# Router of a mixture of experts: rank products moved ahead and made single-pass, counts apart, comparison by differences, half of the first gather put behind the first up steps

### Which function is being tuned?

```python
group_probs = softmax(t @ router_group_w + router_group_b)
g_idx, g_prob = argmax(group_probs), max(group_probs)
exp_logits = einsum("td,gde->tge", t, router_expert_w) + router_expert_b
sel_logits = take_along_axis(exp_logits, g_idx)          # the 8 experts of the token's group
top_logit, top_idx = top_k(sel_logits, 2)
top_w = softmax(top_logit) * g_prob
...
hid = silu(t @ w_gate[g, e]) * (t @ w_up[g, e]) * combine[:, g, e]
y = y + hid @ w_down[g, e]
```

### What was edited?

- The comparisons are made by differences: one subtraction `above` for each tile in place of `is_gt` and `is_equal`, and the comparison with 0 goes into the two combining instructions.
- `member` and copies of the two matrices (`strict_01`, `ones_01`, in the place of `xs_spill`) are of type float32r, so that the rank products need one pass instead of several. Two copies are added on DVE ahead of the layer norm's sums.
- On PE the rank products come ahead of all of `carry(0, ...)`, with one product of `keep_going` (products whose result nobody reads) less. The two products for the counts write bank 3, with a signal of their own.
- On DVE the seven instructions for the two best logits move from ahead of the rank to behind `select`. On ACT the exponential of `w2` moves behind the first gather's copies.
- The first gather makes only blocks 0 and 1 ahead of `up_quad(None, 0)`; blocks 2 and 3 stand between its steps 3 and 4.

```diff
@@ PE
-        keep_going(2, 3)
-        pe.wait_ge(S("router_dve"), 1)
-        carry(0, (0, 1))
+        keep_going(1, 3)
+        pe.wait_ge(S("turned_act"), 5)
         pe.wait_ge(S("router_dve"), 3)
-        mm(B[4][:, 0:32], C("strict"), of(0), start=True, stop=True)
...
+        mm(B[4][:, 0:32], strict_r, of(0), start=True, stop=True)
+        mm(B[4][:, 32:64], strict_r, of(1), start=True, stop=False)
+        mm(B[4][:, 32:64], ones_01, of(0), start=False, stop=True).then_inc(S("router_psum"), 1)
+        mm(B[3][:, 0:32], ones_01, of(0), start=True, stop=False)
+        mm(B[3][:, 0:32], ones_01, of(1), start=False, stop=True).then_inc(S("router_psum"), 1)
+        carry(0, range(4))
...
-            if q == 0 and s_ is None:
-                pe.wait_ge(S("router_dve"), 5)
...
             for k in range(KD):
+                if q == 0 and s_ is None and k == KD // 2:
+                    gather(None, 0, 0, P, blocks=(2, 3))
...
-                gather(None, 0, 0, P)
+                gather(None, 0, 0, P, blocks=(0, 1))
...
                 if q == 0 and s_ is None:
+                    pe.wait_ge(S("router_dve"), 4)
                     carry(1, range(4))
@@ ACT
-        sc.wait_ge(S("router_dve"), 4)
-        act(w2, w2, ACT.Exp).then_inc(S("router_act"), 1)
...
                 gather(None, 0, 0, P)
+                sc.wait_ge(S("router_dve"), 5)
+                act(w2, w2, ACT.Exp).then_inc(S("router_act"), 1)
@@ DVE
+        line(nc.vector.tensor_copy(strict_r, C("strict")))
+        line(nc.vector.tensor_copy(ones_01, C("ones")))
...
-            tt(pairs(larger)[:, i], other, own, ALU.is_gt)
-            last = tt(pairs(equal)[:, i], other, own, ALU.is_equal)
+            last = tt(pairs(above)[:, i], other, own, ALU.subtract)
...
-            last = tt(pairs(equal)[:, i], pairs(equal)[:, i], earlier, ALU.mult)
+            last = stt(pairs(equal)[:, i], pairs(above)[:, i], 0.0, earlier, ALU.is_equal, ALU.mult)
...
-        line(tt(larger, larger, equal, ALU.add))
+        line(stt(larger, above, 0.0, equal, ALU.is_gt, ALU.add))
...
         select(0, 0, 4)
         select(0, 4, 4)
+        dve.wait_ge(S("router_psum"), 3)
+        nc.vector.tensor_copy(counts, B[3][:, 0:32]).then_inc(S("router_dve"), 1)
+        for one_hot, top, place_ in ((oh1, top1, 0.0), (oh2, top2, 1.0)):
```

More of the change, by code:

```diff
@@ L257, in build @@
     xs_spill = cube(reg(KD * SPILL), KD)
+    strict_r, ones_01 = [parts(f"{n}_01", "arena", taken["arena"] - KD * SPILL + P * i, P) for i, n in enumerate(("strict", "ones"))]
+    member = parts("member", "arena", taken["arena"] - KD * SPILL + 2 * P, 2 * 32).rearrange("p (t g e) -> p t g e", t=2, g=NG)
     ysb = X1[:, 2, :]
@@ L265, in build @@
     sl, sl2, oh1, oh2, e8, cmb, both = [cube(reg(2 * NE), 2) for _ in range(7)]
-    picked, member, weight = [reg(2 * 32).rearrange("p (t g e) -> p t g e", t=2, g=NG) for _ in range(3)]
-    larger, equal = [cube(reg(2 * NE * NE), 2) for _ in range(2)]
+    picked, weight = [reg(2 * 32).rearrange("p (t g e) -> p t g e", t=2, g=NG) for _ in range(2)]
+    larger, equal, above = [cube(reg(2 * NE * NE), 2) for _ in range(3)]
     outside, rank, tmp = [cube(reg(2 * 32), 2) for _ in range(3)]
@@ L1158, in gathered, with gather @@
             pe.wait_ge(S(name), total(s_, GATHERS // 2, 2 * NG, n // 2 + 1))
-        def gather(s_, p, first=0, width=PAIR, shift=0):
+        def gather(s_, p, first=0, width=PAIR, shift=0, blocks=range(4)):
             pe.wait_ge(S("sel_made"), pair_made(s_, p) - (1 if width < PAIR and first == 0 else 0))
-            for b in range(4):
+            for b in blocks:
                 if b == 3:
@@ L2386, in _ @@
         last.then_inc(S("router_dve"), 1)
[L2387 to L2392, removed]
         dve.wait_ge(S("router_dve"), 3)
-        line(ts(outside, member.rearrange("p t g e -> p t (g e)"), -1024.0, 1024.0, ALU.mult, ALU.add))
+        line(ts(outside, f32(member.rearrange("p t g e -> p t (g e)")), -1024.0, 1024.0, ALU.mult, ALU.add))
         dve.wait_ge(S("router_psum"), 2)
@@ L2414, in _ @@
         select(0, 4, 4)
-        nc.vector.tensor_copy(counts, B[4][:, 64:96]).then_inc(S("router_dve"), 1)
-        dve.wait_ge(S("router_dve"), 5)
+        dve.wait_ge(S("router_psum"), 3)
+        nc.vector.tensor_copy(counts, B[3][:, 0:32]).then_inc(S("router_dve"), 1)
+        for one_hot, top, place_ in ((oh1, top1, 0.0), (oh2, top2, 1.0)):
+            line(ts(one_hot, sl2, place_, None, ALU.is_equal))
+            line(tt(e8, one_hot, sl, ALU.mult))
+            line(red(top, e8, AX.X, ALU.add))
+        line(tt(w2, top2, top1, ALU.subtract))
+        dve.nop().then_inc(S("router_dve"), 1)
+        dve.wait_ge(S("router_dve"), 4)
         def gathered(s_, n, dst, bk, k0, apart, first=0):
```

### What does the profiler show before the change?

The page is one execution under the profiler, slowest core; times in us unless marked ns, Lnnn a source line. Parts: engine busy times, 40 slices in busy tenths (PEclk is TensorE's granted clock), DMA queues, the critical chain, the costliest instruction groups (busy, mean ns, idle before and its releaser), DMA issues.

```text
span 996.0 us, 14248 instructions
## 1 busy us (share of the span) xinstructions
PE 941.0 (94%) x5875; PEld 730.5 (73%) x5875; DVE 571.9 (57%) x906; ACT 388.9 (39%) x525; POOL 32.6 (3%) x50
## 2 busy tenths in 40 slices
PE   8999999999998999379989999999999999999997
PEld 7998886776875435143568888888888898888885
DVE  5886665995673102010186577665666776666564
ACT  4556414772352111010165555333433454433441
POOL 1410100011000000000000000000000000000000
PEclk9999999999999999798999999999999999999999
DMA  9843600447599999999996424444553445554421
GB/s 323 252 169 115 230 27 1 168 170 307 213 390 391 420 419 419 419 420 420 387 337 219 168 86 158 175 175 170 204 212 130 168 170 177 213 201 168 171 81 43
DMA packets 67562, 226.31 MB, mean 227 GB/s; under 512 B 4128, under 2 KB 5440, under 8 KB 55856
## 3 DMA queue, kind: packets, MB, share of 16 engines
q1 hardware_dynamic: 65648, 220.17, 58.6%
q0 software_dynamic: 1632, 5.26, 1.6%
q10 hardware_dynamic: 224, 0.07, 0.0%
HBM read 224.44 MB, written 1.05 MB: 226 GB/s over the span
## 4 chain that ended last, share of the span: by engine, by line
PE 80%; DVE 8%; DMA 7%; ACT 2%; issue 2%; SPq 0%; ACTq 0%; DVEq 0%
PE bank L1500 16%; PE bank L1489 11%; PE bank L1490 6%; PE bank L1206 5%; PE bank L752 5%; DMA arena<-in_expert_w_up 4%; PE bank L1354 4%; PE bank L1074 2%; PE bank L765 2%; PE bank L1116 2%; PE bank L1416 2%; DMA ring<-in_expert_w_up 2%; PE bank L1358 2%; PE bank L1169 2%; PE bank L797 1%
## 5 line engine op out<-in xcount | busy, mean ns | idle before, releaser
L2606 DVE TENSOR_TENSOR w_lo<-ring,w_hi 128x2048 fp32r<-128x2048 f32 x76 | 170.5, 2287 | 75.8 <-ACT w_hi L1848 75.7
L1848 ACT ACTIVATE w_hi<-ring 128x2048 fp32r<-128x2048 f32 x76 | 141.3, 1915 | 94.6 <-PE bank L1500 86.3
L1489 PE MATMUL bank<-xT_lo_hi,w_hi 128*128 128x512 f32 x480 | 170.0, 398 | 0.0
L1490 PE MATMUL bank<-xT_lo_hi,w_lo 128*128 128x256 f32 x480 | 134.8, 281 | 0.0
L1489 PEld LDWEIGHTS bank<-xT_lo_hi,w_hi 128*128 128x128 f32 x480 | 90.2, 188 | 22.2
L1500 PE MATMUL bank<-w_hi,hidden_hi 128*128 128x512 f32 x256 | 100.0, 391 | 0.0
L1500 PE MATMUL bank<-w_hi,hidden_lo 128*128 128x512 f32 x256 | 99.8, 390 | 0.0
L1500 PE MATMUL bank<-w_lo,hidden_hi 128*128 128x512 f32 x256 | 99.7, 389 | 0.0
L1490 PEld LDWEIGHTS bank<-xT_lo_hi,w_lo 128*128 128x128 f32 x480 | 90.6, 189 | 0.5
L1206 PE MATMUL bank<-ring,arena 128*32 128x512 f32 x256 | 54.2, 636 | 19.7 <-DMA arena<-in_expert_w_up 19.7
L1946 ACT ACTIVATE arena<-bank 128x256 f32<-128x256 f32 x64 | 21.1, 382 | 110.0 <-PE bank L1490 106.2
(11 more groups left out here) (584 smaller groups left out, 1717.7 us busy)
## 6 DMA issues: line engine op xcount, KB each, us to landing
ring<-in_mlp_w_up SPq DMA_DIRECT2D x32, 1024.0 KB, 6.8
ring<-in_mlp_w_down SPq DMA_DIRECT2D x32, 1024.0 KB, 6.1
ring<-in_w_in SPq DMA_DIRECT2D x22, 1024.0 KB, 8.0
ring<-in_expert_w_gate SPq DMA_DIRECT2D x15, 1024.0 KB, 12.5
ring<-in_expert_w_up SPq DMA_DIRECT2D x15, 1024.0 KB, 14.6
ring<-in_expert_w_down SPq DMA_DIRECT2D x14, 1024.0 KB, 18.6
arena<-in_expert_w_down SPq DMA_DIRECT2D x12, 1024.0 KB, 21.5
ring<-in_attn_w_qkv SPq DMA_DIRECT2D x12, 1024.0 KB, 11.9
```

The lines of the kernel that those rows point to most:

```text
L1489: mm(cube(B[4 + c], 2), w_hi[:, at], both_parts(k), start=(k == 0), stop=False)
L1490: last = mm(B[4 + c][:, 0:SEQ], w_lo[:, at], xTH[:, k, 0:SEQ], start=False, stop=(k == KD - 1))
L1848: act(whi[:, n % 2, half], slot(u)[:, half], ACT.Copy).then_inc(S("split_hi"), 1)
L2606: tt(wlo[:, u % SLOTS, half], slot(u)[:, half], f32(whi[:, n % 2, half]), ALU.subtract).then_inc(S("split_lo"), 1)
```

### What were the times without the change?

| | us |
|---|---|
| time, median of 3 runs | 995.81 (995.02 to 997.83) |
| the profiled execution, its own time | 998.08 |
| its span in the profile | 996.0, so 2.08 lie around it |
| PE busy | 941.0 (94%) |
| DVE busy | 571.9 (57%) |
| ACT busy | 388.9 (39%) |
| share of the chain that ended last | PE 80%, DVE 8%, DMA 7%, ACT 2% |

### Faster or slower?

The edit hardly moved the run time (+0.37%).

| | before | after |
|---|---|---|
| time, median (range), 6 runs each on one chip | 995.41 us (993.01 to 997.83) | 998.88 us (998.66 to 999.95) |
| ratio, 95% interval | | 1.0037 (1.0026 to 1.0047) |
| the profiled execution: time, span | 998.08, 996.0 | 998.66, 996.6 |

The change makes the kernel 0.37% slower, 3.5 us. The forecast was +2.4 us. The time lies inside the range, and just past the bound of 0.3%, to which the prediction gave 0.28.

What follows compares the result with a forecast made beforehand. Loads bound the stage from 305 us; only the gap at 292 to 305 could be won. PE late 2.8 + 2.0 = 4.8, less 2.4 absorbed, gives +2.4: 995.81 + 2.4 = 998.2 us, range 994.8 to 1000.6.

Steps and rivals of the forecast that it cites:

- one us after the value: Sign to look for: SP reads `ovi` at 296.0, one us after its value is written.
- 0.13 and a quarter of 0.55: Chance of slower by over 0.3%: all of the slower rival plus a quarter of the main case, given as 0.28.
- The clock's fall: PE's idling of 3.9 us before the down quad halves its clock; costs 2.0 us (0 to 2.8); case's chance 0.55.
- what the queue absorbs: At the load of 373.59, 2.4 of PE's 4.8 us lateness are absorbed, so loads are 2.4 us late.
- The load of 373.59: Full-size expert load landing soonest after issue, 7.5 us; with nothing ahead 1 MB takes 5.1; it sets the absorbed lateness.
- PE's wait that was to end near 421.4: Sign to look for: PE's wait for loads that ended at 418.98 now ends near 421.4.
- (a): Behind the half loads, SP reads `ovi` 0.95 us later and the queue runs empty; later loads 1.0 us late (0 to 1.0).
- (b): Down quad begins at 306.4 instead of 303.62, 2.8 us late; with the clock's price PE is 4.8 us late.
- The clock did not stay up: Rival: clock stays up, PE is 2.8 us late, 2.4 absorbed, (a) decides: +1.0, 996.8 us; chance 0.20.
- The slower rival: Clock stays at 1.2 GHz through the down quad and well into the next up quad: 999.0 to 999.8 us; chance 0.13.
- The faster rival: Queue's gaps close if DVE's chain costs under 1.9 us of slack: loads win 1.5 to 3.4, 992.4 to 994.3; chance 0.12.
- It does not do what it says: Rival: single-pass products and early rank bring nothing, as ACT's scaling ends at 283.11; part of the sum, no own chance.

Runs made afterwards that it cites:

- run 6: Run 4's kernel plus 18 unneeded DVE operations behind the copy of block 3, making PE late but not the counts; 999.86 us, ratio 1.0052.
- Run 2: The kernel before with only the first gather split (blocks 2 and 3 between up steps 3 and 4); 998.72 us, ratio 1.0039.
- run 8: run 7's kernel with the two casts into `ovi` another nine DVE operations later; 998.51 us, ratio 1.0029.
- run 3: The changed kernel plus four products nobody reads in PE's wait for the hidden activations, to keep the clock up; 997.57 us, ratio 1.0023.
- Run 4: The changed kernel with DVE's counts chain (`over` to two instructions behind `ovi`) moved between its copies of blocks 1 and 3; 993.74 us, ratio 0.9984.
- run 1: The changed kernel with all four blocks of the first gather ahead of the up quad again; 995.62 us, ratio 1.0002.
- run 7: The changed kernel with the whole first gather, and the two casts into `ovi` moved behind the first swap of places; 996.58 us, ratio 1.0020.
- run 9: The same kernel as run 7, run once more for another profiled execution; 996.90 us, ratio 1.0014.
- runs 5: run 1's kernel (whole gather) with Run 4's DVE order, counts chain between copies of blocks 1 and 3; 994.84 us, ratio 1.0003.

### Why was the prediction right, and where its size was off?

**The path to the loss was as forecast, step by step.** Times of after on before's scale, with the forecast in brackets: gather 283.7 (283.9), up quad 285.8 (286.2), half loads 289.45 (289.9), block 3's copy 291.4 (291.6), `ovi` written 295.8 (295.95) and read at 295.8 (296.0), next load 299.4 (299.6), hidden activations 304.3 (304.45), down quad 306.7 (306.4). The clock falls in PE's wait, and the down quad takes 5.62 - 3.64 = 1.98 us more (2.0). The 1 MB load that was at 307.44 comes at 312.55, so PE is 5.1 us late (4.8). The gap in the loads comes some 2 us early, at 297.9 to 300.9 (300 to 302). Two slips of the prediction change nothing in this: its sign "one us after the value" goes against its own sum, in which `ovi` is read as soon as it is written, and 0.13 and a quarter of 0.55 add up to 0.27, not 0.28.

**The clock's fall was forecast on a ground that is too narrow.** The prediction took it from the length of waits (a fall after some 4 us, none in 2.51). The waits of 4.20 us here and 4.89 in run 6 fit that. But in other runs the clock fell behind waits of 1.55 to 1.87 us, and behind some waits of 1.55 it did not (last section): that this step came out right is in part luck.

**The step that was mis-sized is the one on what the queue absorbs**: "7.5 - 5.1 = 2.4 us of lateness are absorbed". In after PE is 5.1 us late at the first 1 MB load and the loads are 3.4 late at the end, so 1.7 to 1.8 are absorbed. Run 6, with another lateness and no gap behind the half loads, gives the same: 7.2 - 5.4 = 1.8. Run 2 gives 41.93 - 35.97 - (219.16 - 214.55) = 1.35. With 5.1 and 1.8 the sum would have been +3.3, and 3.5 was measured. The load of 373.59 did not decide alone, either. The queue ran dry first at the load issued at 311.67, which the prediction passed over because it had landed 8.8 us after its issue; it landed 4.7 us after it now (loads by issue: KB, us to landing):

```profile
ring<-in_expert_w_gate SPq DMA_DIRECT2D x1, 1024.0 KB, 4.7
```

Slack read as the difference of two landing times was too large here. A likely reason, not tested by itself, is that a load that finds the queue empty leaves a hole of its own. In run 6 the load issued at 312.73 finds an empty queue: up to 313.60 nothing moves yet, and up to 314.60 only 131 GB/s.

**PE's wait that was to end near 421.4 ended at 421.39**, but on before's scale that is 422.3, 3.3 us late and not 2.4: there the agreement is a coincidence of the two offsets.

**The terms (a) and (b).** That PE's lateness takes the place of the late read, and is not added to it, holds. In run 6, which has no late read, the loss is PE's lateness less 1.8. In after, which has both, the same 1.8 makes 5.1 - 1.8 = 3.3 of the 3.4 us, so that next to nothing is left for the late read to add. By the ratios run 6 (PE 7.2 late) costs 5.2 us, run 8 (next load 3.3 late) 2.9 and after 3.7. The price of (a) was too low: with the clock up, where (a) was to decide with 1.0, run 3 measured 2.3. Its next load is 0.8 us late, and its PE 2.7, of which 1.8 are absorbed; either gives about 0.9. Its own profile, at 996.55 some 1.0 us under its median, is 1.8 us late at the stage's end. What the rest is stays open.

**The rivals.** The clock did not stay up; by run 3 that would have saved about 1.3 us. The slower rival (999.0 to 999.8) came near the size with the wrong cause, since the clock's price was 2.0 and not 2.8. The faster rival named its condition, that DVE's chain be through before SP wants `ovi`. Run 4 makes that true and lands at 993.74, inside the 992.4 to 994.3 given for it. "It does not do what it says" holds for the router's part: the gather comes 1.2 us earlier in this trace, and run 1, which keeps that without the split, is no faster than before.

### What carries over to other kernels?

When work on one engine is split, look for the in-order engine behind it that now waits in the middle of its own list: the gain appears where the first half goes, the loss where the second half's consumer stands. Then move into that wait what does not need the second half; here 20 small instructions, moved past one copy, turned +3.7 us into -1.6 (by the ratios). When a bound queue is fed by places that an engine frees, read the slack of each load as the time by which its issue may come later until the bytes moved fall, and take less than the difference of two landing times: here 1.35 to 1.8 us, where that difference said 2.4.

### What did the runs show of the hardware that was not expected?

**The same kernel's clock falls at different places.** In runs 7 and 9, one kernel, the granted clock is at half in different stretches. First run 7, then run 9:

```profile
276.00:277.00 1.00, 1.00 (x7) 0.50 0.99 418
...
282.00:283.00 1.00, 1.00 (x12) 1.00 1.04 434
```

```profile
276.00:277.00 1.00, 1.00 (x9) 1.00 0.99 418
...
282.00:283.00 1.00, 1.00 (x6) 0.50 1.06 442
```

In run 7 the low stretch passes before the rank products; in run 9 it falls on `carry` and the gather, behind a wait of 1.55 us for `member`. The gather then takes 4.49 us instead of 3.74:

```profile
279.07 0.25 PE L1149 MATMUL bank<-member,strict 128*128 128x32 f32 x1 [1.55 <-DVE member L2386]
...
282.37 4.49 PE L1170 MATMUL bank<-arena,X 128*128 128x128 f32 x32
```

That makes the half loads 1.3 us later (20.95 against 19.60), as late as in before (20.88). It is the whole of what the early rank products win, and perhaps one reason why run 1's median shows no gain. In the profiles of before, of after and of runs 2 and 4 the low stretch lies early; in those of runs 5, 6 and 8 it lies on the gather; in those of runs 1 and 3 there is none, behind the same wait of 1.55 us for `member`. Whether the shortened `keep_going` ahead of the rank products brings this about was not tried.

**A second fall lies at the end of the stage.** Ahead of the last up quad PE makes 60 products that nobody reads (6.81 us) and then waits for a load. In runs 1, 4 and 9 that wait is 1.83, 1.87 and 1.68 us, the granted clock falls to half behind it, and the quad takes 8.70 us; in the other eight profiles the wait is 0.62 to 1.38 us, the clock stays up, and the quad takes 7.0. First run 9, then run 7:

```profile
477.97 0.59 PE L1205 MATMUL bank<-X_xT,arena 128*32 128x512 f32 x1 [1.68 <-DMA ring<-in_expert_w_up]
```

```profile
477.49 0.59 PE L1205 MATMUL bank<-X_xT,arena 128*32 128x512 f32 x1 [0.70 <-DMA ring<-in_expert_w_up]
```

These 1.7 us are most of what the bytes of the three stretches leave unexplained in these runs: by the bytes run 4 should end 2.6 us before the kernel before and ends 0.5 before it, run 1 should end 1.1 before it and ends 1.0 behind it, and run 9 should end 1.2 behind it and ends 2.7 behind it. In the other runs the bytes and the stage's end agree to 0.5 us. So in these executions what earlier loads won was in good part given back by PE's clock at the end of the stage. The length of the wait alone does not tell: in before, the clock stayed up in a wait of 2.51 us behind the experts (1.00 from 502 to 504).
